# Earlier fetch of two weight pieces and of the final norm's vector, and expert loops without a test in 64 pairs

## The diff under test

Slot B's w1 pieces 0 to 3 are issued ahead of the last piece of slot A's w2. Piece 4 is issued when the normed rows have been turned and stored, piece 5 when the last logits are done; pieces 6 and 7 still wait for the block list and the row indices. In the loops over pairs on TensorE, VectorE, ScalarE and GpSimd, the first 64 pairs run without a test; the other 16 run in four groups, with one test for the group and one for each pair in it. The final norm's vector is fetched when slot B's last up product is done, no longer when all rows have been added.

```diff
+SURE = S * TOPK // QB // 2
...
+        def pairs(eng, n_iters, body):
+
+            with eng.Fori(0, SURE) as i:
+                body(i)
+            with eng.Fori(0, (PAIRS - SURE) // 4) as o:
+                with eng.If(o * 4 + SURE < n_iters):
+                    with eng.Fori(0, 4) as k:
+                        with eng.If(o * 4 + k + SURE < n_iters):
+                            body(o * 4 + k + SURE)
...
-            load_last(0)
+            for k in range(4):
+                load_last(k)
             first_w2(W2P - 1)
-            for k in range(1, 4):
-                load_last(k)
-
+
+            sp.wait_ge(xn_turned, 2 * NT)
             for n in range(2):
                 sp.wait_ge(xn_out[n], 16 * NT // 2)
+            load_last(4)
+            sp.wait_ge(logits_done, NT)
+            load_last(5)
             sp.wait_ge(list_ready, 1)
             sp.wait_ge(idx_ready, 1)
-            for k in range(4, KD):
+            for k in range(6, KD):
                 load_last(k)
...
+            sp.wait_ge(up_done, n_iters * 2)
+            sp.dma_start(fin_g, a["final_norm_g"].partition_broadcast(P)).then_inc(f_g, 16)
             sp.wait_ge(rows_added, n_iters * 32 + 48)
-            sp.dma_start(fin_g, a["final_norm_g"].partition_broadcast(P)).then_inc(f_g, 16)
...
-            with pe.Fori(0, PAIRS) as i:
-                with pe.If(i < n_iters):
-                    for m in range(2):
-                        n, b = i * 2 + (m + 1), 1 - m
...
+            def pair(i):
+                for m in range(2):
+                    n, b = i * 2 + (m + 1), 1 - m
...
+            pairs(pe, n_iters, pair)
```

More of the change, by code:

```diff
@@ L1148, in _ @@
             gather(3, 1, True)
[L1149 to L1154, removed]
+            def pair(i):
+                gather(i * 2 + 4, 0, True)
+                scatter(i * 2, 0)
+                gather(i * 2 + 5, 1, True)
+                scatter(i * 2 + 1, 1)
+            pairs(pool, n_iters, pair)
             scatter(n_iters * 2, 0)
@@ L1207, in _, with pair @@
             sigmoid(0)
-            with act.Fori(0, PAIRS) as i:
-                with act.If(i < n_iters):
-                    for m in range(2):
-                        sigmoid(i * 2 + (m + 1))
-                        weigh_y(i * 2 + m, m)
+            def pair(i):
+                for m in range(2):
+                    sigmoid(i * 2 + (m + 1))
+                    weigh_y(i * 2 + m, m)
+            pairs(act, n_iters, pair)
             weigh_y(n_iters * 2, 0)
@@ L1434, in _, with pair @@
             turn_x(2, 0, 1)
[L1435 to L1441, removed]
+            def pair(i):
+                for m in range(2):
+                    n = i * 2 + (m + 1)
+                    add_b2(i * 2 + m, m)
+                    swiglu(n, 1 - m)
+                    turn_x(n + 2, 1 - m, i + (m + 1))
+            pairs(dve, n_iters, pair)
             add_b2(n_iters * 2, 0)
@@ L1560, in _, with pair @@
             up(0, 0, 16, range(0, 8))
-            with pe.Fori(0, PAIRS) as i:
-                with pe.If(i < n_iters):
-                    for m in range(2):
-                        n, b = i * 2 + (m + 1), 1 - m
[L1565 to L1571, removed]
+            def pair(i):
+                for m in range(2):
+                    n, b = i * 2 + (m + 1), 1 - m
+                    now = weights_of(n)
+                    pe.wait_ge(xT_ready, n + 1)
+                    pe.wait_ge(up_taken, n)
+                    up(n, b, now, range(0, 7))
+                    before = weights_of(i * 2 + m)
+                    down(i * 2 + m, m, before)
+                    up(n, b, now, range(7, 8))
+            pairs(pe, n_iters, pair)
             down(n_iters * 2, 0, weights_of(n_iters * 2))
```

## What the kernel has to compute

```python
h = x + mixed @ w_o                                  # 1024 x 1024
xf = rms_norm(h, ffn_norm_g)
logits = xf @ router_w + router_b                    # 32 experts
top_vals, top_idx = lax.top_k(logits, 4); gates = softmax(top_vals)
# each of the 4096 (row, expert) pairs, sorted by expert, in blocks of one expert:
g, u = jnp.split(x_block @ w1[e] + b1[e], 2)         # w1[e]: 1024 x 2048
g = min(g, 7); u = clip(u, -7, 7)
y = (g * sigmoid(1.702 * g) * (u + 1)) @ w2[e] + b2[e]   # w2[e]: 1024 x 1024
h[row] += gate * y
out = rms_norm(h, final_norm_g)
```

## Baseline

| what | value |
|---|---|
| time, median of 3 runs | 2743.67 us (2740.25 to 2748.01) |
| the profiled execution, its own time | 2737.78 us |
| its span in the profile | 2735.9 us |
| granted TensorE clock, mean share of full speed | 0.946 |
| TensorE matmuls, busy | 2476.3 us (91%) |
| weight pieces moved (big<-in_w) | 396 transfers of 1024 KB |
| SyncE's queue, share of 16 DMA engines | 46.4% |
| TensorE idle for weight transfers before the up products, in all | 132.0 us |

### Its profile

The page is one execution under the profiler, slowest core; times in us unless marked ns, Lnnn a source line. Parts: engine busy times, 40 slices in busy tenths (PEclk is TensorE's granted clock), DMA queues, the critical chain, the costliest instruction groups (busy, mean ns, idle before and its releaser), DMA issues.

```text
span 2735.9 us, 56666 instructions
## 1 busy us (share of the span) xinstructions
PE 2476.3 (91%) x21686; PEld 1068.0 (39%) x21687; DVE 876.8 (32%) x2225; ACT 361.9 (13%) x919; POOL 509.0 (19%) x644
## 2 busy tenths in 40 slices
PE   8999888899999959879997997997997999989974
PEld 4644454544444513223432342332432344323321
DVE  4431466511013423223332332332332333323323
ACT  3000455410002300000000000000000000000002
POOL 0000000000001222212231322231331323322221
PEclk9999999999999969979998998998998999989987
DMA  4110000320024695998989869669619358283564
GB/s 146 62 46 0 9 9 1 84 94 23 16 74 145 168 319 190 397 400 334 357 336 396 334 250 349 217 248 362 217 41 381 101 194 303 70 302 120 184 238 146
DMA packets 148210, 523.89 MB, mean 191 GB/s; under 512 B 22064, under 2 KB 58576, under 8 KB 114224
## 3 DMA queue, kind: packets, MB, share of 16 engines
q1 hardware_dynamic: 116624, 484.27, 46.4%
q0 software_dynamic: 29280, 38.59, 7.1%
q10 hardware_dynamic: 2256, 0.39, 0.1%
HBM read 491.37 MB, written 32.54 MB: 191 GB/s over the span
## 4 chain that ended last, share of the span: by engine, by line
PE 51%; DMA 10%; SPq 6%; issue 2%; DVE 1%; POOL 0%; ACT 0%; DVEq 0%; another core or an unknown queue 0%; POOLq 0%; ACTq 0%
PE xbank L1535 31%; PE xbank L1549 16%; DMA big<-in_w 8%; PE xbank L1487 3%; SPq L1082 2%; SPq L1072 2%; SPq L1077 1%; DMA acc_rows<-big 0%; DVE big L1448 0%; PE xbank L1472 0%; DMA slot_rows<-big 0%; PE xbank L1459 0%; DMA loop_s<-xn_rows,idxg 0%; POOL slot_rows L1109 0%; SPq L1009 0%
## 5 line engine op out<-in xcount | busy, mean ns | idle before, releaser
L1535 PE MATMUL xbank<-big,loop_s 128*32 128x512 f32 x9280 | 1088.4, 616 | 141.4 <-DMA big<-in_w 132.0
L1535 PEld LDWEIGHTS xbank<-big,loop_s 128*32 128x32 f32 x9280 | 293.8, 111 | 840.3 <-issue 644.6
L1549 PE MATMUL xbank<-big,loop_s 128*32 128x256 f32 x9280 | 536.7, 383 | 7.8 <-issue 5.3
L1549 PEld LDWEIGHTS xbank<-big,loop_s 128*32 128x32 f32 x9280 | 302.2, 111 | 285.1 <-issue 108.0
L1402 DVE TENSOR_TENSOR xbank<-xbank,biases 128x256 f32<-128x256 f32 x145 | 62.7, 433 | 1086.0 <-PE xbank L1549 1086.0
L1197 ACT ACTIVATE loop_s<-loop_s 128x256 f32<-128x256 f32 x145 | 60.4, 417 | 1578.7 <-DVE loop_s L1414 1578.7
L1129 POOL DMA_INDIRECT acc_rows<-loop_s,idxs x145 | 232.0, 1600 | 122.6 <-POOL idxs L1126 112.3
L624 PE MATMUL pair<-big 128*128 128x512 f32 (+1 forms) x640 | 252.7, 550 | 0.6 <-DMA big<-in_w_in 0.6
L1126 POOL COPY idxs<-idx_all 128x1 int32 x145 | 47.3, 326 | 1009.6 <-ACT loop_s L1203 913.7
L1119 POOL DMA_INDIRECT loop_s<-xn_rows,idxg x148 | 148.2, 1001 | 121.4 <-POOL idxg L1116 109.1
L624 PEld LDWEIGHTS pair<-big 128*128 128x128 f32 x640 | 118.9, 190 | 114.6 <-issue 110.3
(11 more groups left out here) (233 smaller groups left out, 1606.2 us busy)
## 6 DMA issues: line engine op xcount, KB each, us to landing
big<-in_w SPq DMA_DIRECT2D x396, 1024.0 KB, 7.7
biases<-bias_rows SPq DMA_DIRECT2D x132, 96.0 KB
big<-in_x SPq DMA_DIRECT2D x16, 512.0 KB, 5.2
big<-in_w_in SPq DMA_DIRECT2D x4, 2048.0 KB, 8.0
big<-in_w_in SPq DMA_DIRECT2D x16, 512.0 KB, 4.1
big<-in_w_o SPq DMA_DIRECT2D x1, 4096.0 KB, 27.0
acc_rows<-big SPq DMA_DIRECT2D x8, 512.0 KB, 3.0
xn_rows<-big SPq DMA_DIRECT2D x8, 512.0 KB
```

What stands on the lines that cost most here:

```text
L1535: ins = pe.matmul(up_bank[b][QB * c:QB * c + QB, :].rearrange("p (h k q) -> p h k q", h=2, q=QB), xT[b][:, QB * k:QB * k + QB], w1k[b][k]. ...
L1549: ins = pe.matmul(y_bank[b][QB * j:QB * j + QB, 0:DG], actT[b][:, QB * k:QB * k + QB], w2r[b][:, k, j * DG:(j + 1) * DG], start=(k == 0), ...
```

## Forecast, written ahead of the run

Bound in turn by transfers at the start of the expert loop, TensorE inside it, and a serial tail. Terms: -5.4 + 1.5 - 2 - 1.5 = -7.4 us, to about 2736 us, range 2729 to 2744.

## On the chip

The kernel needs nearly the same time, 0.28% less.

| what | before | after |
|---|---|---|
| median of 15 runs each | 2742.24 us (2738.20 to 2750.71) | 2735.30 us (2732.15 to 2745.31) |
| ratio after / before, 95% interval | | 0.9972 (0.9963 to 0.9980) |
| profiled execution, its own time | 2737.78 us | 2735.30 us |
| its span, granted clock | 2735.9 us, 0.946 | 2733.1 us, 0.948 |

The kernel became about 7 us faster, by the medians 2742.24 - 2735.30 = 6.94 us. So the traces are not subtracted from end to end: short stretches are compared, each counted from an event inside the same trace.

A forecast was written before the change was run, and what follows sets the result against it.

The forecast's parts named there:

- Start, the gain: Before the expert loop: moving slot B's pieces 4 and 5 (2.1 MB) ends the late w1 wait 5.4 us earlier.
- Start, what is given back: Before the expert loop: moved pieces travel while the slot table is written, its landing taking 9.36 us; estimated cost 1.5 us.
- Start, what lasts: Across the expert loop: later waits start from TensorE releasing a slot, so the 5.4 us shift should last throughout.
- The slower way: At the table's landing and first gather: moved pieces stretch both by 9 us each, giving about 2754 us; slower chance 0.07.
- Loop: Inside the expert loop: a pair's 20.64 us already hides its test, so removing it in 64 pairs brings nothing by itself.
- Exit: Where the expert loop ends: 2.20 us of issue through eight empty pairs before the last down product nearly vanishes, about 2 us.
- Tail: At the final norm: fetching the 0.5 MB vector ahead saves about 1.4 us plus a little issue, counted as 1.5 us.

## Review

### Why the prediction was right, and which terms were mis-sized

The main cause of the gain of 7 us is the sum of three separate savings, none of them in the body of the loop. The exit of the expert loop gives about 3.3 us (time with the loops changed alone: ratio 0.9988, interval 0.9977 to 1.0000) and is the largest part in the traces (3.2 us). The two pieces fetched early give about 2.6 us net at the start of the loop in the traces (alone, in time: 3.6 us, ratio 0.9987, interval 0.9976 to 0.9998). The norm vector fetched early gives about 1.4 us in the traces (alone: ratio 0.9994, interval 0.9984 to 1.0003, so not told apart from no change). The three ratios add to 0.31%, and the whole change measured 0.28% (0.9972, interval 0.9963 to 0.9980); with intervals of 0.1% to either side for each part, that agrees but does not fix the shares. In the trace of the whole change, against the means of the traces without each part, the stretch from the slot table's landing to the last up matmuls is 2.0 us shorter (1715.35 us), the exit 2.8 us and the tail 1.2 us, 6.0 us in all; the first of these is not clear of the spread of 1.5 us.

The prediction of 2736 us (gain 7.4 us) met 2735.30 us, and that is partly luck: it counted 3.9 us net for the start, which measured 2.6 us, and 2 us for the exit, which measured 3.2 us, so two errors of over 1 us cancelled.

- Start, the gain. The prediction said that 2.1 MB less in the full stretch ends the wait for the late w1 piece 5.4 us earlier. That held: from the first block to the last late piece it took 38.1 to 39.0 us in the three kernels without the earlier fetch and 33.1 to 33.4 us in those with it, 5.3 us less by the means.
- Start, what is given back. The prediction took off 1.5 us, for a later landing of the slot table. Here the place was wrong and the size too small. The landing took 9.4 to 13.0 us without the earlier fetch and 10.5 to 11.9 us with it. The gather that reads the table back paid: 2.5 to 2.8 us without, 5.2 to 5.5 us with the moved pieces, and TensorE's first block started 2.8 us later after the landing. With the two pieces cut to 32 columns, which leaves 2 MB of traffic out, the gather took 3.42 us, which shows that the bytes are most of the cause. The step that failed is the reading of a mean: a DMA share of 0.62 over 45 us was taken for a half-empty stretch, while in stretches of 5 us the share was 0.91 to 1.12 from 955 to 975 us. The room lay before 955 us, ahead of the two pieces (the first of them was issued at 957.36 us), and in the last 10 us (0.53 and 0.11), where the gather runs. The gather is issued by GpSimd and the pieces by SyncE. The Trainium skill, "DMA: Bandwidth & Descriptors", section "Issuing engines are not separate DMA queues", says that transfers issued by different engines run on the same 16 DMA engines and interleave. This trace agrees, with 2.61 us becoming 5.22 us.
- Start, what lasts. The prediction said that the shift should last to the end of the loop, as later waits start from TensorE releasing a slot. The traces do not bear this out: from the table's landing to the last up matmuls the two kernels with the whole fetch took 1.3 us less by the means, not 2.6 us, and with the two pieces cut to 32 columns a lead of 4.5 us at the start was 0 at the end. From 1036 to 2690 us TensorE waited 124.1 to 128.1 us for weights in the three kernels without the earlier fetch and 127.2, 127.9 and 128.3 us in the three with it. Which of the later waits take the lead back is open.
- The slower way. The prediction's 2754 us, with landing and gather 9 us longer each, counts the 1.5 us for the landing a second time; without that it is about 2753 us. The gather grew by 2.7 us and the landing not at all beyond its spread.
- Loop. The prediction said that removing the test in 64 pairs brings nothing by itself. A pair took 20.64 us with tests and without, between the same two groups of matmuls.
- Exit. The prediction gave about 2 us for the walk through empty pairs. TensorE's idle time ahead of the last down product fell from 5.30 to 5.36 us to 3.24 us, 2.1 us, as said. Left out was TensorE's clock: after the long idle time the product started at half clock in the trace before (granted 0.50), and it took 5.2 to 5.9 us in four kernels with the old loop; with the new one it took 3.66 us (granted 1.00 at its start) and 4.95 us (0.50). From the start of the last up matmuls to the last scatter's landing it was 18.9, 18.9, 18.0 and 18.7 us in the four kernels with the old loop, 14.9 and 15.9 us in the two with the new one: 3.2 us by the means, against 2 us predicted.
- Exit, the price of one turn. The Trainium skill, "Advanced Engine Details and Errata", section "Control Flow Timing", gives about 108 ns for a compare-and-branch and 51 ns for a plain branch; by these, eight empty turns would be an estimated 1.3 us of branches. No run here splits the idle time into turns, so how much of the 2.1 us saved is branches is not shown.
- Tail. The prediction gave 1.5 us. The first read became ready 1.8 us sooner with the vector's fetch moved alone, and 1.4 us of that reached the end. The rest was lost behind the last scaling of the rows: from its end to the end of the span, where the last store lands, it was 5.46 us in this kernel and 6.05 us with the whole change, against 4.7 to 5.05 us in the four kernels with the old fetch. Why that store takes longer is open.

### What to carry to other kernels

A mean DMA share over a stretch does not say when there is room: cut the stretch to the length of the transfer to be moved, and look at which short transfer runs in the gap that is left. A bulk transfer moved there can delay that one; here a gather of 2.5 to 2.8 us took 5.2 to 5.5 us. A lead won at the start of a loop is worth only what is left of it at the end: measure it there too. A test in a loop can cost nothing while the loop runs through (20.64 us a pair with and without it), and the walk through empty turns shows at the exit (2.1 us here). An idle time of 3 to 5 us on TensorE can also cost the clock of the product behind it.

### What was not expected of the hardware

The table's last landing varied from 9.36 to 13.02 us between executions in which nothing about it had changed, so one pair of traces would have put as much as 3.7 us on the change. When the exit walk was gone, the next limit showed in the kernel with the loops alone: the last scatter waited for the landing of the scatter before it, which took 4.94 us, and not for the last down product. By the path of the other traces, 1.4 us from the product's end to the scatter's first step, that cost about 0.3 us.
